# First tile of a gated Hawk/HGRN2 block: constants before x, gate maps and mask later in the queues, longer planned landing of x loads

## The edit

The work on the constants (DP) that needs only the parameters goes from `setup_late`, where it waited for RB, to `setup`, ahead of the first x. The load of the identity and mask, the loads of WX and WA and the casts and memsets that belong to them go to a new `setup_consts`, emitted at 0.17 instead of -0.31; the memsets of KEEP and BREF go from VectorE to GpSimd. The buffer IDB, which stood for six constants at once, is split into one for each. In `ht_first`, the last group's two partial squares go to TensorE in two matmuls instead of being added first. Each x load gets 8000 ns of planned landing more in tiles 0 to 3 and 2000 ns more after. Of the second half of the first tile's i groups, two move from phase 1 to phase 2. With the given GATES0, the merge gates keep the places that they had.

```diff
+XLAT = 8000.0
+GATES0 = (4, 4, 4, 4)
+I1_FIRST = 2
...
-            own = op.cost if op.dma_sem is None else self.DMA_LAT + op.nbytes / self.DMA_RATE
+            own = op.cost if op.dma_sem is None else self.DMA_LAT + op.lat + op.nbytes / self.DMA_RATE
...
-                    op.end = min(sp_free, dma_free) + self.DMA_LAT
+                    op.end = min(sp_free, dma_free) + self.DMA_LAT + op.lat
...
-            P.emit("sp", lambda e: e.dma_start(out=T[:, :], in_=xv[tile, j]), writes=[b], dma_sem=s_xr[i], cost=450.0, nbytes=1 << 19, after=after)
+            P.emit("sp", lambda e: e.dma_start(out=T[:, :], in_=xv[tile, j]), writes=[b], dma_sem=s_xr[i], cost=450.0, nbytes=1 << 19, after=after, lat=XLAT if tile < 4 else 2000.0)
...
+            def ones(S, bS, g):
+                P.emit("pe", lambda e: e.matmul(ps.f32, ONF[:, :], S[:, :], start=(g == 0), stop=(g == 4)), [bS, b_ONF], [ps],
+                       cost=1100.0, bias=FB, chain="rb")
...
-                dve(lambda e, S=S, B=B: e.tensor_tensor(S[:, :], S[:, :], B[:, :], ALU.add), [bS, bB], [bS], 615.0, bias=FB)
-                P.emit("pe", lambda e, S=S, g=g: e.matmul(ps.f32, ONF[:, :], S[:, :], start=(g == 0), stop=(g == 3)), [bS, b_IDB], [ps],
-                       cost=1800.0, bias=FB, chain="rb")
+                if g < 3:
+                    dve(lambda e, S=S, B=B: e.tensor_tensor(S[:, :], S[:, :], B[:, :], ALU.add), [bS, bB], [bS], 615.0, bias=FB)
+                ones(S, bS, g)
+                if g == 3:
+                    ones(B, bB, 4)
...
         def setup():
...
-            dve(lambda e: e.memset(ONF[:, :], 1.0), [], [b_IDB], 100.0)
-            dve(lambda e: e.memset(EPSC[:, :], EPS), [], [b_IDB], 100.0)
-            dve(lambda e: e.memset(NHALF[:, :], -0.5), [], [b_IDB], 100.0)
-
-        def setup_late():
-            P.emit("sp", lambda e: e.dma_start(out=CST, in_=dram["consts"]), writes=b_cst, dma_sem=s_c[2], cost=450.0, nbytes=130000, after=XF[3:])
-            P.emit("pool", lambda e: e.dma_start(out=WX[:, :, :], in_=dram["rg_wx"]), writes=[b_WX], dma_sem=s_c[3], cost=560.0, nbytes=1 << 19, chain="load")
-            P.emit("pool", lambda e: e.dma_start(out=WA[:, :, :], in_=dram["rg_wa"]), writes=[b_WA], dma_sem=s_c[4], cost=560.0, nbytes=1 << 19, chain="load")
+            dve(lambda e: e.memset(EPSC[:, :], EPS), [], [b_EPSC], 60.0, FB)
+            act(lambda e: e.activation(SMALL[:, 47:48], EPSC[:, :], AF.Exp), [b_EPSC], [Buf("warm")], 200.0, T_LE, FB)
             d = [b_DP]
-            dv = lambda fn, r: P.emit("dve", fn, r + d, d, cost=100.0, after=FIRST)
-            al = lambda fn, r: P.emit("act", fn, r + d, d, cost=200.0, table=T_LE, bias=FB, after=FIRST)
+            dv = lambda fn, r: P.emit("dve", fn, r + d, d, cost=170.0, bias=FB)
+            al = lambda fn, r: P.emit("act", fn, r + d, d, cost=210.0, table=T_LE, bias=FB)
...
+        def setup_consts():
+            hold = [P.chains["dense"]]
+            P.emit("sp", lambda e: e.dma_start(out=CST, in_=dram["consts"]), writes=b_cst, dma_sem=s_c[2], cost=450.0, nbytes=130000, after=hold, lat=6000.0)
+            P.emit("pool", lambda e: e.dma_start(out=WX[:, :, :], in_=dram["rg_wx"]), writes=[b_WX], dma_sem=s_c[3], cost=560.0, nbytes=1 << 19, chain="load")
+            P.emit("pool", lambda e: e.dma_start(out=WA[:, :, :], in_=dram["rg_wa"]), writes=[b_WA], dma_sem=s_c[4], cost=560.0, nbytes=1 << 19, chain="load")
+            dve(lambda e: e.tensor_copy(IDB[:, :], CST[:, 0:128]), b_cst, [b_IDB], 230.0)
+            dve(lambda e: e.tensor_copy(IDF[:, :], CST[:, 0:128]), b_cst, [b_IDF], 230.0)
+            dve(lambda e: e.tensor_copy(MSK[:, :], CST[:, 128:256]), b_cst, [b_MSK], 230.0)
+            pool(lambda e: e.memset(KEEP[:, :], 1.0), [], [b_KEEP], 600.0)
...
         at(-0.31, setup_late)
+        at(0.17, setup_consts)
...
-                N += [(i_group, t, 1, e) for e in range(4)]
+                N += [(i_group, t, 1, e) for e in range(4 if t else I1_FIRST)]
+            if c == 2:
+                N += [(i_group, 0, 1, e) for e in range(I1_FIRST, 4)]
```

More of the change, by code:

```diff
@@ L22 @@
 RESIDENT = 8
+XLAT = 8000.0
+GATES0 = (4, 4, 4, 4)
+I1_FIRST = 2
+FIRST_GATES = [("gma", 0, e) for e in range(8)] + [("gmb", 0, e) for e in range(8)]
 AB = 3000.0
@@ L96 @@
     __slots__ = ("eng", "fn", "deps", "order", "succ", "dma_sem", "nbytes", "sig", "need_sig", "cost", "table",
-                 "key", "npred", "ready", "end", "seq", "bias", "banks", "chain", "takes")
+                 "key", "npred", "ready", "end", "seq", "bias", "banks", "chain", "takes", "lat")
     def __init__(self, eng, fn, dma_sem, cost, table, nbytes, bias, seq):
@@ L119, in __init__ @@
         self.takes = None
+        self.lat = 0.0
 class Prog:
@@ L136, in __init__, with emit @@
         self.chains = {}
-    def emit(self, eng, fn, reads=(), writes=(), dma_sem=None, cost=100.0, table=0, nbytes=0, bias=0.0, chain=None, after=()):
+    def emit(self, eng, fn, reads=(), writes=(), dma_sem=None, cost=100.0, table=0, nbytes=0, bias=0.0, chain=None, after=(), lat=0.0):
         op = Op(eng, fn, dma_sem, cost, table, nbytes, bias, len(self.all))
+        op.lat = lat
         deps = {}
@@ L303, in arrange @@
                     sp_free = max(sp_free, now) + min(2 * took, dma_free - now)
-                    op.end = min(sp_free, dma_free) + self.DMA_LAT
+                    op.end = min(sp_free, dma_free) + self.DMA_LAT + op.lat
                 else:
-                    op.end = dma_free + self.DMA_LAT
+                    op.end = dma_free + self.DMA_LAT + op.lat
             else:
@@ L483, in _build @@
         b_IDB, b_RB, b_WX, b_WA = Buf("IDB"), Buf("RB"), Buf("WX"), Buf("WA")
+        b_EPSC, b_ONF, b_NH, b_IDF, b_MSK, b_KEEP = bl("K", 6)
         b_HT = [bl("HT%d_" % i, NCH) for i in range(2)]
@@ L522, in rsqrt_small @@
             pool(lambda e: e.tensor_scalar(SMALL[:, c0:c0 + w], SMALL[:, c0:c0 + w], 1.0 / n, EPS, ALU.mult, ALU.add), [bs], [bs], 300.0, bias=bias)
-            pool(lambda e: e.tensor_tensor(SMALL[:, c0:c0 + w], SMALL[:, c0:c0 + w], NHALF[:, 0:w], ALU.pow), [bs, b_IDB], [bs], 60.0 + 220.0 * w, bias=bias)
+            pool(lambda e: e.tensor_tensor(SMALL[:, c0:c0 + w], SMALL[:, c0:c0 + w], NHALF[:, 0:w], ALU.pow), [bs, b_NH], [bs], 60.0 + 220.0 * w, bias=bias)
             return SMALL[:, c0:c0 + w]
@@ L551, in ht_first @@
                 dve(lambda e, B=B, T=T: e.tensor_tensor(B[:, :], T[:, TT:D], T[:, TT:D], ALU.mult), b, [bB], 615.0, bias=FB)
-                dve(lambda e, S=S, B=B: e.tensor_tensor(S[:, :], S[:, :], B[:, :], ALU.add), [bS, bB], [bS], 615.0, bias=FB)
-                P.emit("pe", lambda e, S=S, g=g: e.matmul(ps.f32, ONF[:, :], S[:, :], start=(g == 0), stop=(g == 3)), [bS, b_IDB], [ps],
-                       cost=1800.0, bias=FB, chain="rb")
-            act(lambda e: e.activation(RB[:, :], ps.f32, AF.Ln, bias=EPSC[:, 0:1], scale=1.0 / D), [ps, b_IDB], [b_RB], 590.0, T_LE, bias=FB)
+                if g < 3:
[3 more added lines that the diff above has]
+                    ones(B, bB, 4)
+            act(lambda e: e.activation(RB[:, :], ps.f32, AF.Ln, bias=EPSC[:, 0:1], scale=1.0 / D), [ps, b_EPSC], [b_RB], 590.0, T_LE, bias=FB)
             FIRST.append(act(lambda e: e.activation(RB[:, :], RB[:, :], AF.Exp, scale=-0.5), [b_RB], [b_RB], 530.0, T_LE, bias=FB))
@@ L574, in ht_make @@
                 G, bg, _ = r_DG.take()
-                dve(lambda e, G=G, j=j: e.tensor_scalar(G[:, :], IDF[:, :], rs[:, j:j + 1], None, ALU.mult), [b_IDB, b_SMX], [bg], 210.0)
+                dve(lambda e, G=G, j=j: e.tensor_scalar(G[:, :], IDF[:, :], rs[:, j:j + 1], None, ALU.mult), [b_IDF, b_SMX], [bg], 210.0)
                 P.emit("pe", lambda e, G=G, j=j: e.matmul(pt.f32[:, j * 128:(j + 1) * 128], ONF[:, :], G[:, :], start=True, stop=True),
-                       [bg, b_IDB], [pt], cost=230.0, chain="rb")
+                       [bg, b_ONF], [pt], cost=230.0, chain="rb")
             act(lambda e: e.activation(RB[:, :], pt.f32, AF.Copy), [pt], [b_RB], 490.0)
@@ L711, in decay_unit @@
             act(lambda e: e.activation(B[:, :], S[:, :], AF.Ln, bias=dp(8 + m), scale=dp(40 + m)), [bS, b_DP], [bB], 700.0, T_LE)
-            dve(lambda e: e.tensor_tensor_scan(B[:, :], KEEP[:, :], B[:, :], 0.0, ALU.mult, ALU.add), [bB, b_IDB], [bB], 1130.0)
+            dve(lambda e: e.tensor_tensor_scan(B[:, :], KEEP[:, :], B[:, :], 0.0, ALU.mult, ALU.add), [bB, b_KEEP], [bB], 1130.0)
             dve(lambda e: e.tensor_copy(BREF[:, m, 1:9], B[:, 63::64]), [bB], [b_BREF[m]], 100.0)
@@ L775, in att_a @@
             dve(lambda e: e.tensor_tensor(T[:, :, :], pa.f32.rearrange("p (h t) -> p h t", h=4),
-                                          MSK[:, :].unsqueeze(1).to_broadcast([128, 4, 128]), ALU.mult), [pa, b_IDB], [bT], 615.0, bias=AB)
+                                          MSK[:, :].unsqueeze(1).to_broadcast([128, 4, 128]), ALU.mult), [pa, b_MSK], [bT], 615.0, bias=AB)
```

(24 more changed lines are left out.)

## The program it belongs to

```python
h = rms_norm(x, norm_g)                       # x: (16, 2048, 1024) float32
z = h @ w_in                                  # 8192 columns
xa, ga, q, f_pre, i_in, gb, gm = split(z)
# branch A: depthwise conv of width 4, then a gated linear recurrence
xa = causal_depthwise_conv(xa, conv_w, conv_b)
gate_i = sigmoid(block_diag(xa, rg_wx) + rg_bx);  gate_r = sigmoid(block_diag(xa, rg_wa) + rg_ba)
log_a = -8 * gate_r * softplus(-rg_lambda);       a = exp(log_a)
ya = scan(a, sqrt(1 - a*a) * gate_i * xa) * silu(ga)
# branch B: HGRN2, 8 heads of 128, chunks of 64
f = lb + (1 - lb) * sigmoid(f_pre);  k = 1 - f;   # lb from softmax(hg_lb_logits)
o = hgrn2_chunked(silu(q), k, i_in, log(f))
yb = rms_norm(o, hg_norm_g) * silu(gb)
# merge
g_a, g_b = split(sigmoid(gm + b_merge))
x = x + (g_a * (ya @ proj_a) + g_b * (yb @ proj_b)) @ w_out
return rms_norm(x, final_norm_g)
```

## Baseline

| what | value |
|---|---|
| median of 3 runs | 1411.43 us (1410.95 to 1411.98) |
| the profiled execution's own time | 1411.75 us |
| span of the profiled core (core 2) | 1408.6 us |
| spans of the 8 cores | 1404.3 to 1408.6 us |
| TensorE (PE) busy | 1348.1 us, 96% |
| VectorE (DVE) busy | 1022.4 us, 73% |
| ScalarE (ACT) busy | 973.9 us, 69% |
| GpSimd (POOL) busy | 414.6 us, 29% |
| chain that ended last | PE 87%, ACT 4%, issue 3%, DMA 3%, DVE 2% |
| x loads, median from issue to landing | 8.3 us |
| weight loads with cast, median to landing | 11.5 us |

### Its profile

The page is one execution under the profiler, slowest core; times in us unless marked ns, Lnnn a source line. Parts: engine busy times, 40 slices in busy tenths (PEclk is TensorE's granted clock), DMA queues, the critical chain, the costliest instruction groups (busy, mean ns, idle before and its releaser), DMA issues.

```text
span 1408.6 us, 26227 instructions; the slowest of 8 cores (1404.3 to 1408.6 us)
## 1 busy us (share of the span) xinstructions
PE 1348.1 (96%) x7183; PEld 654.4 (46%) x7328; DVE 1022.4 (73%) x1866; ACT 973.9 (69%) x2119; POOL 414.6 (29%) x756
## 2 busy tenths in 40 slices
PE   5978899999999999999999999999999999999996
PEld 1434444544445444454444444454444544444442
DVE  5666588677777776787767887678786777777565
ACT  4778777667777676777765777756777666778651
POOL 4334354435433343332322231122311022111110
PEclk9999999999999999999999999999999999999998
DMA  9999699998999999998999759765576456554472
GB/s 171 176 201 217 106 136 154 172 174 185 198 190 176 215 192 216 198 193 219 225 249 230 191 149 252 184 168 171 149 212 171 130 154 185 148 138 133 115 222 75
DMA packets 120670, 251.48 MB, mean 179 GB/s; under 512 B 13520, under 2 KB 13648, under 8 KB 119632
## 3 DMA queue, kind: packets, MB, share of 16 engines
q0 software_dynamic: 46368, 89.94, 42.8%
q1 hardware_dynamic: 74160, 159.86, 37.8%
HBM read 301.91 MB, written 37.75 MB: 241 GB/s over the span
## 4 chain that ended last, share of the span: by engine, by line
PE 87%; ACT 4%; issue 3%; DMA 3%; DVE 2%; POOL 0%; DVEq 0%; ACTq 0%; SPq 0%; POOLq 0%
PE PS L618 65%; PE PS L626 14%; DMA XR<-x 1%; PE PS L809 1%; PE PS L771 1%; PE PS L826 1%; PE PS L774 1%; PE PS L669 1%; PE PS L792 1%; PE PS L807 1%; PE PS L666 1%; DMA WS<-wpk 1%; ACT SBF L797 1%; PE PS L576 0%; DMA GA<-xt 0%
## 5 line engine op out<-in xcount | busy, mean ns | idle before, releaser
L618 PE MATMUL PS<-HT,WS 128*128 128x512 bf16 x3496 | 826.7, 380 | 20.2 <-ACT QT L699 10.3
L618 PEld LDWEIGHTS PS<-HT,WS 128*128 128x128 bf16 x3584 | 346.8, 98 | 397.6 <-issue 27.4
L608 POOL DMA_DIRECT2D WS<-wpk x305 | 166.9, 551 | 412.7 <-PE PS L618 272.3
L655 DVE SCALAR_TENSOR_TENSOR XC<-XA,PAR,XC 128x512 f32<-128x512 f32 x192 | 141.9, 745 | 1.2
L618 PE MATMUL PS<-SG,WS 128*128 128x512 bf16 x501 | 114.5, 379 | 0.8
L618 PE MATMUL PS<-SGB,WS 128*128 128x512 bf16 x500 | 113.7, 379 | 0.5
L775 DVE TENSOR_TENSOR ATT<-PS,MSK 128x512 bf16<-128x512 f32 x64 | 44.2, 691 | 96.0 <-PE PS L774 80.6
L523 POOL TENSOR_TENSOR SMALL<-SMALL,NHALF 128x4 f32<-128x4 f32 (+1 forms) x102 | 109.0, 1069 | 11.8
L522 POOL TENSOR_SCALAR SMALL<-SMALL 128x4 f32<-128x4 f32 (+1 forms) x102 | 46.6, 457 | 198.6 <-ACT JNK L814 140.8
L797 ACT ACTIVATE SBF<-ST,G 128x128 bf16<-128x128 f32 x192 | 76.1, 396 | 22.6 <-DVE ST L801 17.7
L752 ACT ACTIVATE SGB<-PS 128x512 bf16<-128x512 f32 x64 | 38.2, 597 | 70.3 <-PE PS L618 68.9
(11 more groups left out here) (130 smaller groups left out, 2352.4 us busy)
## 6 DMA issues: line engine op xcount, KB each, us to landing
WS<-wbf SPq DMA_DIRECT2D x335, 256.0 KB, 3.8
WS<-wpk POOLq DMA_DIRECT2D x305, 256.0 KB, 11.5
XR<-x SPq DMA_DIRECT2D x60, 512.0 KB, 8.3
wbf<-WS SPq DMA_DIRECT2D x80, 256.0 KB, 10.0
y<-XR SPq DMA_DIRECT2D x31, 512.0 KB, 4.9
HT<-xt POOLq DMA_DIRECT2D x7, 1024.0 KB, 13.0
WR<-wpk POOLq DMA_DIRECT2D x8, 256.0 KB, 17.6
GA<-xt SPq DMA_DIRECT2D x2, 512.0 KB, 6.8
```

Source lines behind the costliest of these rows:

```text
L608: P.emit("pool", lambda e: e.dma_start(out=W.phys[:, :], in_=dram["wpk"][k]), [], [W], dma_sem=s_ws[1], cost=560.0, nbytes=1 << 19, after= ...
L618: P.emit("pe", lambda e, k=k: e.matmul(ps.f32, W.phys[:, k * 128:(k + 1) * 128], src(k), start=(k == 0), stop=(k == 7)), [W] + src_bufs(k) ...
L655: dve(lambda e, k=k: e.scalar_tensor_tensor(C[:, :], X[:, k:k + TT], par(P_CW + 8 * k + m), C[:, :], ALU.mult, ALU.add), [bX, bC, b_PAR], ...
```

## Expected

The prediction took TensorE, busy for 96% of the span, to bound the kernel. It summed 4 + 6 + 2 = 12 us, less about 2 given back to transfers, and forecast 1401 us, range 1391 to 1410.

## Timing with the edit

Change in run time: -0.4%.

The changed kernel takes 1406.01 us (median) against 1411.29 us for the kernel before, both timed together: a ratio of 0.996 with a 95% interval of 0.9944 to 0.9976, that is 5.3 us less. The profiled execution took 1405.57 us; its slowest core, core 1, has a span of 1403.8 us.

A forecast was written before the change was run, and what follows sets the result against it.

The forecast's parts named there:

- The start: First tile, before the first scaled HT: moving casts and constants out of VectorE's queue lets dense work start about 4 us earlier.
- the wait for weights and the wait for HT are the same microseconds: At the start, TensorE's 1.90 us weights wait behind WX and WA goes too, counted within the same 4 us.
- The x loads: Tile 1's x loads: longer planned landing wins 6 us, two thirds of 8.9 us TensorE idle, plus 2 for the clock.
- The idle time of 140 to 160 us: TensorE's 4.3 us idle in that stretch, left out of the gain.
- The 2 us given back to transfers: About 2 us subtracted because a TensorE running ahead gives them back to transfers whose share is already 1.04.
- The early constants on ScalarE: The constants' early ScalarE work only frees an engine that isn't the bound; no gain was counted.
- The rival: Later x loads' extra 2 us shifts every tile's greedy order; seven tiles lose some 2 us each, 1415 us; slower: 0.07.

## Review

### Why the prediction was half right

The forecast was 1401 us with a range of 1391 to 1410; the measurement is 1406.0, faster as forecast, with 5.3 us gained where 10 to 12 were summed. That it fell inside the range is partly luck: the largest term of the sum did not come as worked out, and a part of the gain came from idle time that the forecast had left alone.

**The main cause.** The dense work (the projections, on TensorE) starts about 5 us earlier, and this outlasts the first change of tile, at about 90 to 160 us, only because ScalarE no longer waits there for x, the rows of the next tile. Progress is counted here in dense weight loads, TensorE's loads of projection weights in the order of the program, 5632 in all. On cores 0 to 3, TensorE's idle time up to the 560th of them falls from 33.0 to 27.0 us: 4.3 less at the start, 3.8 less at the change of tile (280th to 480th load, 17.3 to 13.5), 0.8 less between, and 2.7 more in a new hole at 42 us. Neither half of the change does it alone: the span of cores 0 to 3 is 1407.8 us for the kernel before, 1408.8 with all of the change but the longer planned landing, 1404.8 with the longer landing alone, 1401.4 with both. With the start alone the 4.1 us won there are lost again, 2.7 in that hole and 2.2 at the change of tile, where idle time grows to 19.5 us.

**The start, counted as 4 us: right.** The first scaled HT (the normalised x that the projections read) starts at 18.45 us instead of 22.77, and the 25th dense weight load of TensorE at 23.4 instead of 28.1. The reason was right too: with the casts and their constants put back into VectorE's queue, the 25th came at 25.6 us and the 80th at 39.2 instead of 35.7.

**That the wait for weights and the wait for HT are the same microseconds: right.** With the loads of WX and WA put back, TensorE waits 1.82 us for weights again, yet the 25th dense weight load comes only 0.4 us later.

**The x loads, counted as 6 us of TensorE's idle time at 90 to 120 us and 2 us of clock: this step failed.** It took all of that idle time to be the wait for x and two thirds of it to be free. The wait for x did go, but another limit lay just beneath it: ScalarE's exp and log batch, which yields the next K tiles. TensorE now waits for these, 8.0 us at 80 to 120 us, where it had waited 8.4 us for an eviction behind the squares of x, and is as idle there as before (9.5 us at 90 to 120 us, against 8.95). The clock did not rise either: over 90 to 120 us the granted clock was 0.83 on three of cores 0 to 3 and 0.89 on the fourth, in both kernels. On the kernel before, the longer landing alone brought 2.3 us of time (3.0 us of span). With the earlier start it is worth 7.4 us of span (1408.8 to 1401.4), since without it that start only makes ScalarE wait longer for x (6.7 us instead of 5.9) and in a worse place, in the middle of the batch (5.3 to 6.7 us of it): TensorE takes 23.4 us instead of 17.5 from the 280th to the 306th dense weight load.

**The idle time of 140 to 160 us, left alone: wrong.** Here the x-load half does pay: 0.4 us idle instead of 4.3. From the 424th to the 480th dense weight load TensorE is idle for 3.1 us in the kernel before and with the earlier start alone, 0.2 with the longer landing alone, and 0.0 in the changed kernel. So this part goes with the longer landing; which row of the new order does it was not taken apart.

**The 2 us given back to transfers: the cause was another and the size nearly double.** No wait of TensorE for a transfer appears in the changed kernel's first 190 us. What is given back is 3.8 us between the 80th and the 112th dense weight load: the new order puts a WX matmul (a gate's) among the i groups (one of the projections), where it waits 2.5 us for its input from VectorE, and the granted clock at 40 to 50 us is 0.83 on the slowest core. With that one matmul in its old place, 2.1 us of it stayed won and the span fell by another 2.3 us to 1399.1.

**The early constants on ScalarE: off the path, as said, but not tested alone.** Neither were the two i groups that moved. Between 7 and 42 us the kernel before loads ScalarE's tables six times (1.28 us each); the changed one does so once, and once more at 1.3 us into the span, before x is there. The Trainium skill, page "ScalarE: Activation LUTs", section "What ACT_TABLE_LOAD costs", gives about 1283 ns for the load, which agrees, and about 1380 ns of draining besides, which does not show here: the activation before the load at 42.78 us ends at 42.77, and the one that follows it starts at 44.08.

**The rival, that the greedy order of later tiles would shift and lose 2 us in each: it did not come.** From the 560th to the last dense weight load the lead goes from 6.6 to 7.3 us.

### What to carry to other kernels

Before idle time of the bounding engine is credited to the wait that a profile names, ask when the next thing that this engine needs there would be ready without it: taking away the first wait may only uncover the next. A late input that is planned too early costs all that stands behind it in its engine's queue, and an earlier start of everything else lets more of that wait show, so an earlier start and the place of such work are to be changed together. Follow the lead along a counter of the work, such as the n-th weight load: it shows where microseconds are won, given back and won again, which the two end times hide. Where a new order moves work that the counter does not count, compare idle time between the same counts instead.

### What the runs showed of the hardware

The x loads (512 KB) issued between 50 and 140 us of the kernel before and of the changed one were in flight for 8 to 19 us on the profiled cores (medians 10.4 and 9.3 us), while the DMA share at 80 to 140 us was 0.99 to 1.11; the same form of load has a median of 7.7 to 8.3 us over the whole span. The landing time to plan with in this kernel is that of the stretch, not the median of the span.

A hole of 2.5 us in TensorE's work at 42 us went with a granted clock of 0.83 over 40 to 50 us on core 1 of the changed kernel, and of 1.00 on core 2, whose hole was as long. The 0.83 is a mean over the stretch, between the levels of 1.2 and 2.4 GHz; two cores with the same program and the same wait need not pay the same for it. Between the 80th and the 112th dense weight load, around this hole, the cores with 1.00 (0 and 2) took 11.0 us and those with 0.83 (1 and 3) 12.1 to 12.2.
